# An attention epilogue step moved behind a row-maximum reduction on VectorE

## The edit

In every tile but the first of a run, VectorE executes `out_lo` of the previous tile after the second reduction of head 3 instead of before it. The call in the tail of a run stays where it was.

```diff
                         if h or not first:
                             combine(*back(r, h, 1))
-                        if h == 3 and not first:
-                            out_lo(r - 1)
                         maxima(r, h, 1)
                         if h == 2 and not first:
                             out_sum(r - 1)
+                        if h == 3 and not first:
+                            out_lo(r - 1)
```

## The computation

```python
def _diff_attend(q, k, v, lam):
    s = jnp.einsum('bhcqd,bhckd->bhcqk', q, k, preferred_element_type=jnp.float32) * (A_DQK ** -0.5)
    p = jax.nn.softmax(s, axis=-1)
    w = p[:, :, 0] - lam * p[:, :, 1]
    return jnp.einsum('bhqk,bhkd->bhqd', w.astype(v.dtype), v)

def _diff_head_out(o, g, lam_init):
    b, h, t, dv = o.shape
    o = _rms_norm(o.transpose(0, 2, 1, 3), g, eps=1e-5) * (1.0 - lam_init)
    return o.reshape(b, t, h * dv)
```

## The kernel as it stood

| what | value |
|---|---|
| time, median of 3 | 3142.96 us (3142.11 to 3145.01) |
| profiled execution, time and span | 3142.96 us, 3141.2 us |
| PE busy | 2874.5 us (92%) |
| DVE busy | 1948.8 us (62%) |
| ACT busy | 1237.3 us (39%) |
| POOL busy | 561.1 us (18%) |
| L2128 row maxima on DVE | 144 times, 195.3 us |
| L2171 `out_lo` on DVE | 18 times, median 482 ns |
| DVE, ACT, PE busy in 500 to 690 us (layer 0 attention) | 162.18, 140.58, 149.93 of 190 us |

### Profiler output for the unedited kernel

How to read it: one execution, slowest core, us unless ns; L and a number is a source line. 1 busy time by engine, 2 the same in 40 slices (tenths; PEclk the granted TensorE clock), 3 DMA queues, 4 the chain that set the end, 5 groups by cost and what they waited for, 6 DMA issues and landing times.

```text
span 3141.2 us, 47187 instructions
## 1 busy us (share of the span) xinstructions
PE 2874.5 (92%) x17730; PEld 1612.0 (51%) x17730; DVE 1948.8 (62%) x2706; ACT 1237.3 (39%) x2368; POOL 561.1 (18%) x449
## 2 busy tenths in 40 slices
PE   5999886889889999999998999987889989999997
PEld 3555643554436556757755554544554434444443
DVE  5876786982575305636646686678864673374765
ACT  5212456873543213313324311447764542231332
POOL 0022010001218101202212004010003170121211
PEclk8999996999999999999998799999999999999998
DMA  5211111221143321111141311113222422111133
GB/s 212 74 41 36 36 46 65 92 79 68 61 147 128 108 86 41 43 39 55 41 148 41 140 47 41 40 47 111 107 84 87 139 97 79 47 56 52 54 146 109
DMA packets 69316, 248.95 MB, mean 79 GB/s; under 512 B 9248, under 2 KB 10016, under 8 KB 69152
## 3 DMA queue, kind: packets, MB, share of 16 engines
q1 hardware_dynamic: 68000, 241.44, 22.3%
q10 hardware_dynamic: 1152, 5.24, 0.4%
HBM read 221.75 MB, written 19.92 MB: 77 GB/s over the span
## 4 chain that ended last, share of the span: by engine, by line
PE 59%; issue 20%; DVE 12%; ACT 5%; DMA 2%; POOL 1%; SPq 1%; DVEq 0%; POOLq 0%; ACTq 0%
PE PS L801 38%; PE PS L970 14%; DVE wlo L1925 2%; PE PS L822 2%; DVE R L2102 1%; ACT whi L1418 1%; DVE R L2089 1%; DMA stage<-in_w_gu 1%; PE PS L1175 1%; ACT SW L1776 1%; DMA R<-in_w_ada 1%; ACT R L1533 1%; ACT X L1535 1%; DVE X L2378 1%; PE PS L1220 1%
## 5 line engine op out<-in xcount | busy, mean ns | idle before, releaser
L801 PE MATMUL PS<-R,whi 128*128 128x512 f16 (+1 forms) x4992 | 1359.5, 360 | 46.5 <-DVE wlo L1925 30.2
L801 PE MATMUL PS<-R,wlo 128*128 128x512 f16 (+1 forms) x2496 | 897.8, 360 | 0.0
L801 PEld LDWEIGHTS PS<-R,whi 128*128 128x128 f16 x4992 | 487.8, 99 | 550.5 <-issue 53.0
L970 PE MATMUL PS<-R,whi 128*128 128x256 f16 (+2 forms) x2352 | 510.4, 326 | 0.3 <-DVE wlo L1938 0.3
L1925 DVE SCALAR_TENSOR_TENSOR wlo<-stage,whi 128x1024 f16<-128x1024 f32 (+1 forms) x204 | 282.8, 1387 | 358.8 <-ACT whi L1418 357.7
L801 PEld LDWEIGHTS PS<-R,wlo 128*128 128x128 f16 x2496 | 245.9, 99 | 242.4 <-issue 10.3
L970 PE MATMUL PS<-R,wlo 128*128 128x256 f16 (+2 forms) x1176 | 319.3, 326 | 0.0
L970 PEld LDWEIGHTS PS<-R,whi 128*128 128x128 f16 x2352 | 229.9, 98 | 152.6 <-DVE wlo L1938 0.8
L1418 ACT ACTIVATE whi<-stage 128x1024 f16<-128x1024 f32 (+1 forms) x204 | 210.4, 1032 | 134.1 <-PE PS L801 85.0
L2128 DVE TENSOR_REDUCE tiny<-PS 128x1 f32<-128x1280 f32 (+1 forms) x144 | 195.3, 1368 | 24.7 <-PE PS L998 22.5
L1954 DVE TENSOR_TENSOR X<-X,PS 128x256 f32<-128x256 f32 (+2 forms) x294 | 150.8, 549 | 95.7 <-PE PS L970 95.5
(11 more groups left out here) (227 smaller groups left out, 3556.5 us busy)
## 6 DMA issues: line engine op xcount, KB each, us to landing
stage<-in_w_gu SPq DMA_DIRECT2D x120, 512.0 KB, 3.8
X<-in_w_ada SPq DMA_DIRECT2D x60, 512.0 KB, 3.2
stage<-in_w_down SPq DMA_DIRECT2D x48, 512.0 KB, 3.3
stage<-in_w_in SPq DMA_DIRECT2D x44, 512.0 KB, 3.3
stage<-in_w_out SPq DMA_DIRECT2D x32, 512.0 KB, 3.2
h_save<-R SPq DMA_DIRECT2D x24, 640.0 KB, 5.3
R<-h_save SPq DMA_DIRECT2D x24, 640.0 KB, 4.8
T<-in_w_ada SPq DMA_DIRECT2D x20, 512.0 KB, 3.5
```

The costliest lines, as they stand in the source:

```text
L801: last = mm(slot(into, t0, t1)[:, c0 - t0:c1 - t0], w[:, j, k, :], row, start=(k == 0 and q == 0), stop=(k == K - 1 and q == 2))
L970: last = mm(s_bank(nf, t, o, n), w[:, j, k0 + k, :], row, start=(k == 0 and x == 0), stop=(k == PAIRS - 1 and x == 2))
```

## On the chip

New time over old: 1.0056, so slower.

| | before | changed |
|---|---|---|
| median | 3142.96 us (3140.15 to 3148.46, 5 runs) | 3162.82 us (3155.49 to 3166.67, 5 runs) |
| profiled execution, time and span | 3142.96 us, 3141.2 us | 3156.76 us, 3154.9 us |

The ratio is 1.0056, with an interval of 1.0041 to 1.0072: the changed kernel is 0.56% slower, about 17.6 us (3143 x 0.0056); the two medians alone are 19.86 us apart. Its profiled execution lies near the fast end of its runs, so the traces show somewhat less than the medians.

What follows compares the result with a forecast made beforehand. The prediction took VectorE and the loop of TensorE and ScalarE as both close to full in the attention tiles. Delays of 7 x 0.7 + 7 x 0.45 = 8 us gave 3151 us, within 3145 to 3156.

Steps and rivals of the forecast that it cites:

- TensorE waits for the correction and starts about 0.7 us late in layer 0 and 0.5 us late in layer 1: Head 3 of pipelined tiles: modulation matmuls L926 wait for L2171, beginning at 609.3 instead of 608.57, in layer 1 2227.35 instead of 2226.87.
- No later slack takes the delay back: Behind L926, value products, ScalarE's copies L1501, the next exponential, L933 and head 1's scores follow late; no slack was found.
- The reduction's earlier start lets ScalarE begin the last exponential sooner: Head 3: reduction L2128 starts at 607.24 instead of 607.63, so ScalarE's last exponential starts some 0.35 us sooner.
- Seven tiles of 0.7 us and seven of 0.45 us, 8 us in all, 3151 us: Seven pipelined latent tiles in each layer, 7 x 0.7 + 7 x 0.45 = 8 us; the context tile adds next to nothing.
- All seven tiles of a layer lose the same: The sum gave each of a layer's seven pipelined latent tiles one loss: 0.7 us, or 0.45 us in layer 1.
- VectorE and the loop of TensorE and ScalarE are both close to full, so a shift on either can reach the end: Attention tiles: VectorE runs almost without a gap, so a shift of a few tenths of a microsecond can reach the end.

## Afterwards

### Why the prediction was right in direction and too small

The main cause: TensorE waits, ahead of the modulation and value matmuls of head 3, for `out_lo`, the correction that was moved behind a 1.48 us reduction. It starts them 0.65 us later in a tile of layer 0 and 0.49 us later in one of layer 1, some 1 us later in the last tile of each layer, and the granted clock of TensorE falls behind this wait in more tiles than before. With VectorE's old order and that wait alone put on TensorE, the kernel took 3164.55 us against the changed kernel's 3162.82; with the new order and the reduction shortened so that the wait was over in time, it took 3141.03 us against 3141.66 with the old order. So all of the loss comes through this wait.

- *TensorE waits for the correction and starts about 0.7 us late in layer 0 and 0.5 us late in layer 1.* Right but for the last tile of each layer: 0.65 and 0.49 us in the trace (the sum took 0.45 for the second). In the last tile of layer 0 the profile names the correction as what ended a wait of 1.34 us. The correction reads columns 256 to 511 of PSUM bank 7, and those matmuls write columns 0 to 255 of it. The Trainium skill, "PSUM — Partial Sum Buffer", section "PSUM bank collisions raise a hardware error", says that two engines at one bank and the same partitions collide even on disjoint columns, so that semaphores have to guard by bank. No run here lets them collide; the trace shows only the wait.
- *No later slack takes the delay back.* Right: with score matmuls made a second time in TensorE's two waits of head 3, which kept the granted clock at 1.00, the first five tiles of layer 0 took 24.63 to 24.68 us instead of 23.99, longer by the delay itself. The path is the one that was forecast: values, ScalarE's copies, the exponential, the scores of the next head. ScalarE's copy L1501 waits 0.82 us for the value products where it waited for nothing before.
- *The reduction's earlier start lets ScalarE begin the last exponential sooner.* Right and worth nothing: it begins 3.23 us behind the combination (612.05 - 608.82) instead of 3.61 us (609.38 - 605.77), and ScalarE then waits for TensorE. With the old order and the wait alone put on TensorE nothing begins sooner, and the time was the same, 3164.55 us.
- *Seven tiles of 0.7 us and seven of 0.45 us, 8 us in all, 3151 us.* This is the step that failed. The sum held the delay and left TensorE's clock as it was. The loss was 17.6 us (interval 12.9 to 22.6), and the time of 3162.82 us lies above the range that ended at 3156. The missing term is the low clock: in head 3 TensorE already idles 1.59 us for VectorE's combination, and the new wait adds 0.57 us, with some 1.2 us of matmuls between the two. After that the granted clock fell to 0.52 from 612.2 to 615.6 us, the value products took 2.40 us instead of 1.31, and the tile 26.23 us instead of 24.65. Of the six steady tiles of each layer, one had such a stretch in the kernel before (25.51 and 25.80 us); in the changed kernel four had it in layer 0 (26.05, 26.23, 26.23 and 25.04 us) and two in layer 1 (26.21 and 25.80 us), each with a granted clock of 0.93 over the tile. With the new order kept and the reduction shortened, so that the wait was over in time, it was one in each layer again. The sign of it stood in the rows read for the forecast: the 16 modulation matmuls took 0.65 us in the layer 0 tile and 1.08 us in the layer 1 tile, and the forecast made nothing of the difference.
- *All seven tiles of a layer lose the same.* Also off, by less. In the last one no score matmuls stand ahead of the wait: the delay was about 0.95 us in layer 0 and 1.13 us in layer 1, so the delays add up to some 9 us and not 8 (6 x 0.65 + 0.95 + 6 x 0.49 + 1.13). In layer 1 the granted clock fell there too, to 0.76 where it was 1.00 before, and the stretch took 21.33 us instead of 17.25, the largest single loss in the trace.
- *The size of the missing term.* With score matmuls repeated in TensorE's two waits the delay stayed, the granted clock was 1.00 through the steady tiles, and the time fell from 3162.82 to 3148.88 us: 14 us. Some 3 us of that the kernel before pays as well, in its two tiles at the low clock (25.51 - 23.99 and 25.80 - 24.30), so by this estimate 11 us are new; with the 9 us of delay that makes 20, within the measured interval. It is an estimate only: the last tile of layer 0 ran at the low clock even with the repeated matmuls (0.76, 21.37 us instead of 17.52), and runs of one kernel differ by several us. The Trainium skill, "TensorE: Matmul & The Clock Gate", section "Part 1: The HAM clock gate", says that "the default state is throttled, and activity releases the throttle". The trace agrees: 0.52 behind the idle time, 1.00 in the steady tiles with matmuls repeated in the waits.
- *VectorE and the loop of TensorE and ScalarE are both close to full, so a shift on either can reach the end.* Half wrong. In the old order, with head 3's second reduction cut by 1.07 us, a tile at full clock stayed at 23.99 us and the time at a ratio of 0.9994 (0.9985 to 1.0004), so VectorE did not set the pace though its rows have almost no gaps. A wait on TensorE alone gave the whole loss. The forecast named the right path, but not because VectorE was full.

What stays open: why the low clock comes in some tiles and not in others that look alike, and more often in layer 0 than in layer 1; and whether one of the two repeats alone would have held the clock. Outside the attention the changed kernel's profiled execution was 3.0 us shorter; nothing was changed there, and runs of the kernel before differ by up to 9.6 us among themselves (3138.99 to 3148.56).

### What to carry to other kernels

Before an instruction is moved, look for whoever waits on its semaphore: here 0.48 us of VectorE work, done some 1.4 us later in a tile, cost 17.6 us because TensorE waited for it, though taking 1.07 us of work off VectorE in each tile gained nothing measurable. Look at the last pass of a loop by itself, as the work that hid the wait can be missing there (delay 1.13 us instead of 0.49). In this kernel TensorE already idled in the tile, and a further wait of half a microsecond had a second price, its clock: read the granted clock of the stretch and put low-clock tiles (here 1.5 us each) into the range. To tell the two apart, repeat matmuls in the gap: where the granted clock then stays at 1.00, what comes back is the clock and what stays is the delay.

### What the runs showed of the hardware that was not expected

TensorE's granted clock fell to 0.52, its lower level, behind two short waits, 1.59 and 0.57 us, with some 1.2 us of matmuls between them. With score matmuls repeated in both waits (0.70 and 0.38 us in the rows), which left waits of 1.06 and 0.35 us, it stayed at 1.00 in all twelve steady tiles, and the kernel with the extra matmuls was the faster by 14 us.
